# First loads, first weight units and the last dense chunk in a new order, in a two-layer decoder trunk

### What does this kernel compute?

```python
def swiglu(h, w_gate, w_up, w_down):
    return (jax.nn.silu(h @ w_gate) * (h @ w_up)) @ w_down

for layer in range(DEPTH):
    h = rmsnorm(x, mix_norm_w[layer])
    x = x + hybrid_mixer(h, w_in[layer], ..., w_out[layer], cos, sin)
    h = rmsnorm(x, ffn_norm_w[layer])
    if layer % 2 == 0:
        x = x + swiglu(h, dense_w_gate[i], dense_w_up[i], dense_w_down[i])
    else:
        x = x + moe_swiglu(h, moe_router[i], moe_w_gate[i], moe_w_up[i], moe_w_down[i])
return rmsnorm(x, final_norm_w)
```

### What was edited?

At the start, SyncE issues the loads in the order: first half of x, the identity part of the constants (with a semaphore of its own), the norm weights (until now the first load of ScalarE's own queue), second half of x, and then the weight units; the rest of the constants goes behind the first two weight units. ScalarE and VectorE split unit 0 before they evict the first half of the transposed x, and unit 1 before the second half. TensorE does 10 matmuls on zeros before the first transposition and 8 after it, and transposes the second half of x only after the products of unit 0 with the first half.

In the dense block the last chunk is taken apart. The loop runs five times instead of six. The sixth chunk's two down units stand behind the up products of the seventh chunk. The seventh chunk's `turn` stands between these two down units, and its result goes to buffers of its own, `last_hi` and `last_lo`. The last two down products (`deep_pair`) come after both.

```diff
+        last_hi = place("last_hi", [P, 4, SEQ], F32R)
+        last_lo = place("last_lo", [P, 4, SEQ], F32R)
...
         @block.sync
         def _(sp):
-            for t in range(2):
-                sp.dma_start(res[:, t, :], x[0, t * P:(t + 1) * P, :]).then_inc(x_in[t], 16)
-            sp.dma_start(cst[:], consts).then_inc(consts_in, 16)
+            sp.dma_start(res[:, 0, :], x[0, 0:P, :]).then_inc(x_in[0], 16)
+            sp.dma_start(cst[:, 0:P], consts[:, 0:P]).then_inc(ident_in, 16)
+            sp.dma_start(norm_w[:], mix_norm_w[0:1, :].partition_broadcast(P)).then_inc(norm_w_in, 16)
+            sp.dma_start(res[:, 1, :], x[0, P:2 * P, :]).then_inc(x_in[1], 16)
...
                     if layer == 0 and c == 1:
 
+                        sp.dma_start(cst[:, P:], consts[:, P:]).then_inc(consts_in, 16)
...
+            with sp.Fori(0, FCH - 2) as i:
+                up_then_gate(DENSE0 + 2, i * 512, i)
                 for h in range(2):
                     load(DENSE0 + 6 + h, deep_unit(down, i * 512 + h * 2 * P), i)
+            up_then_gate(DENSE0 + 32, (FCH - 2) * 512, 0)
             for h in range(2):
-                load(DENSE0 + 38 + h, wide_unit(up, h * 512, (FCH - 1) * 512))
+                load(DENSE0 + 36 + h, wide_unit(up, h * 512, (FCH - 1) * 512))
+            for h in range(2):
+                load(DENSE0 + 38 + h, deep_unit(down, (FCH - 2) * 512 + h * 2 * P))
             for h in range(2):
                 load(DENSE0 + 40 + h, deep_unit(down, (FCH - 1) * 512 + h * 2 * P))
...
+                pe.wait_ge(ident_in, 16)
                 pe.wait_ge(normed, 2 * q + t + 1)
...
+                if q == 0:
+                    keep_warm(10)
                 turn_normed(q, 0)
                 if q:
                     pe.wait_ge(res_added, 2 * q)
                 else:
-                    turn_normed(q, 1)
+                    keep_warm(8)
                 wait_split(pe, j, 0)
                 pe.wait_ge(xT_lo_ready, 4 * q + 2)
                 half_products(0, 0)
-                if q:
-                    turn_normed(q, 1)
+                turn_normed(q, 1)
                 wait_split(pe, j + 1, 0)
...
+                with pe.Fori(0, FCH - 2) as i:
+                    up_then_gate(DENSE0 + 2, i, i)
                     for h in range(2):
                         deep_unit(DENSE0 + 6 + h, dnT_hi, dnT_lo, 2 * h, SUMS, False, False, i)
+                up_then_gate(DENSE0 + 32, 0, FCH - 2)
                 for h in range(2):
-                    wide_unit(DENSE0 + 38 + h, xT_hi, xT_lo, 4 * h, [2, 3])
+                    wide_unit(DENSE0 + 36 + h, xT_hi, xT_lo, 4 * h, [2, 3])
+                deep_unit(DENSE0 + 38, dnT_hi, dnT_lo, 0, SUMS, False, False)
                 turn(FCH)
+                deep_unit(DENSE0 + 39, dnT_hi, dnT_lo, 2, SUMS, False, False)
                 pe.wait_ge(dnT_hi_ready, FCH)
                 pe.wait_ge(dnT_lo_ready, FCH)
-                deep_pair(DENSE0 + 40, dnT_hi, dnT_lo, 0, SUMS)
+                deep_pair(DENSE0 + 40, last_hi, last_lo, 0, SUMS)
...
+            split_hi(act, 0)
             turn_normed(0, 0)
-            split_hi(act, 0)
+            split_hi(act, 1)
             turn_normed(0, 1)
-            split_hi(act, 1)
             split_hi(act, 2)
...
+                step(DENSE0 + 32, 0, FCH - 2, DENSE0 + 34)
+                split_lo(dve, DENSE0 + 38)
+                split_lo(dve, DENSE0 + 39)
+                dve.wait_ge(unit_used, DENSE0 + 38)
+                activate(FCH)
+                split_lo(dve, DENSE0 + 40)
                 split_lo(dve, DENSE0 + 41)
-                dve.wait_ge(unit_used, DENSE0 + 40)
-                activate(FCH)
-                turn(FCH)
+                turn(FCH, last_hi, last_lo)
...
+            split_lo(dve, 0)
             turn_normed(0, 0)
-            split_lo(dve, 0)
+            split_lo(dve, 1)
             turn_normed(0, 1)
-            split_lo(dve, 1)
             split_lo(dve, 2)
```

More of the change, by code:

```diff
@@ L245, in hybrid_trunk_kernel @@
         norm_w_in = sem("norm_w_in")
+        ident_in = sem("ident_in")
         consts_in = sem("consts_in")
@@ L435, in _, with up_then_gate @@
                 load(DENSE0 + h, wide_unit(gate, h * 512, 0))
-            with sp.Fori(0, 6) as i:
+            def up_then_gate(n, col, r):
                 for h in range(2):
-                    load(DENSE0 + 2 + h, wide_unit(up, h * 512, i * 512), i)
+                    load(n + h, wide_unit(up, h * 512, col), r)
                 for h in range(2):
-                    load(DENSE0 + 4 + h, wide_unit(gate, h * 512, i * 512 + 512), i)
+                    load(n + 2 + h, wide_unit(gate, h * 512, col + 512), r)
+            with sp.Fori(0, FCH - 2) as i:
+                up_then_gate(DENSE0 + 2, i * 512, i)
                 for h in range(2):
                     load(DENSE0 + 6 + h, deep_unit(down, i * 512 + h * 2 * P), i)
+            up_then_gate(DENSE0 + 32, (FCH - 2) * 512, 0)
             for h in range(2):
-                load(DENSE0 + 38 + h, wide_unit(up, h * 512, (FCH - 1) * 512))
+                load(DENSE0 + 36 + h, wide_unit(up, h * 512, (FCH - 1) * 512))
+            for h in range(2):
+                load(DENSE0 + 38 + h, deep_unit(down, (FCH - 2) * 512 + h * 2 * P))
             for h in range(2):
@@ L799, in turn, with up_then_gate @@
                     last.then_inc(dnT_ps, 1)
-                with pe.Fori(0, 6) as i:
+                def up_then_gate(n, r, i):
                     for h in range(2):
-                        wide_unit(DENSE0 + 2 + h, xT_hi, xT_lo, 4 * h, [2, 3], i)
+                        wide_unit(n + h, xT_hi, xT_lo, 4 * h, [2, 3], r)
                     pe.wait_ge(dn_silu, i + 1)
-                    wide_unit(DENSE0 + 4, xT_hi, xT_lo, 0, [0, 1], i)
+                    wide_unit(n + 2, xT_hi, xT_lo, 0, [0, 1], r)
                     turn(i + 1)
-                    wide_unit(DENSE0 + 5, xT_hi, xT_lo, 4, [0, 1], i)
+                    wide_unit(n + 3, xT_hi, xT_lo, 4, [0, 1], r)
                     pe.wait_ge(dnT_hi_ready, i + 1)
                     pe.wait_ge(dnT_lo_ready, i + 1)
+                with pe.Fori(0, FCH - 2) as i:
+                    up_then_gate(DENSE0 + 2, i, i)
                     for h in range(2):
                         deep_unit(DENSE0 + 6 + h, dnT_hi, dnT_lo, 2 * h, SUMS, False, False, i)
+                up_then_gate(DENSE0 + 32, 0, FCH - 2)
                 for h in range(2):
-                    wide_unit(DENSE0 + 38 + h, xT_hi, xT_lo, 4 * h, [2, 3])
+                    wide_unit(DENSE0 + 36 + h, xT_hi, xT_lo, 4 * h, [2, 3])
+                deep_unit(DENSE0 + 38, dnT_hi, dnT_lo, 0, SUMS, False, False)
                 turn(FCH)
+                deep_unit(DENSE0 + 39, dnT_hi, dnT_lo, 2, SUMS, False, False)
                 pe.wait_ge(dnT_hi_ready, FCH)
                 pe.wait_ge(dnT_lo_ready, FCH)
-                deep_pair(DENSE0 + 40, dnT_hi, dnT_lo, 0, SUMS)
+                deep_pair(DENSE0 + 40, last_hi, last_lo, 0, SUMS)
             def route():
@@ L835, in route @@
                 keep_warm(14)
+                pe.wait_ge(consts_in, 16)
                 pe.wait_ge(chosen_ready, 1)
@@ L918, in experts @@
                 expert(NEXP - 1, True)
-            pe.wait_ge(consts_in, 16)
             pe.wait_ge(zeros_set, 1)
@@ L943, in load_norm_w @@
                 act.dma_start(norm_w[:], weights[q].partition_broadcast(P)).then_inc(norm_w_in, 16)
-            load_norm_w(0)
             chain = Chain(scalar_chain, act)
@@ L1091, in silu, with turn @@
                     run(dn_sil[:], ps[:, 0:2, :], ACT.Silu).then_inc(dn_silu, 1)
-                def turn(i):
+                def turn(i, o=dnT_hi):
                     act.wait_ge(dnT_ps, i)
-                    run(dnT_hi[:].rearrange("p k (t n) -> p t k n", t=2),
+                    run(o[:].rearrange("p k (t n) -> p t k n", t=2),
                         ps[:, 2:4, :].rearrange("p t (k n) -> p t k n", k=4), ACT.Copy).then_inc(dnT_hi_ready, 1)
@@ L1112, in dense @@
                 split_hi(act, DENSE0 + 41)
-                turn(FCH)
+                turn(FCH, last_hi)
             def experts(base, done):
@@ L1464, in activate, with turn @@
                     v.tensor_tensor(dn_act[:], dn_sil[:], ps[:, 2:4, :], ALU.mult).then_inc(hidden_ready, 1)
-                def turn(i):
+                def turn(i, hi=dnT_hi, lo=dnT_lo):
                     dve.wait_ge(dnT_hi_ready, i)
@@ L1469, in turn @@
                         tok = slice(t * P, t * P + P)
-                        last = v.tensor_tensor(dnT_lo[:, :, tok],
+                        last = v.tensor_tensor(lo[:, :, tok],
                                                ps[:, 2 + t, :].rearrange("p (k n) -> p k n", k=4),
-                                               dnT_hi[:, :, tok].bitcast(F32), ALU.subtract)
+                                               hi[:, :, tok].bitcast(F32), ALU.subtract)
```

(19 more changed lines are left out.)

### What does the profiler show before the change?

One profiled execution on the slowest core, in us unless ns is written; L12 is line 12 of the kernel. 1 busy time (PEld: TensorE's weight loads), 2 busy tenths in 40 slices (PEclk: granted clock), 3 DMA queues, 4 the chain that ended last, 5 costly groups with the idle time before them and its releaser, 6 DMA issues.

```text
span 1827.1 us, 22923 instructions
## 1 busy us (share of the span) xinstructions
PE 1787.5 (98%) x8459; PEld 1469.8 (80%) x8459; DVE 1319.3 (72%) x940; ACT 1060.4 (58%) x810; POOL 0.8 (0%) x7
## 2 busy tenths in 40 slices
PE   7999999999989999999999999999999999999996
PEld 5887887888867988878888888888888888888885
DVE  6554555444465545658888888888888888888886
ACT  4444444334343444447767777677777677677774
POOL 0000000000000000000000000000000000000000
PEclk9999999999999899989999999999999999999999
DMA  9444554555534445649999999989899999899990
GB/s 336 147 139 140 183 200 165 199 184 184 190 132 151 139 140 205 248 179 347 367 341 356 367 330 366 365 326 379 334 344 364 339 364 368 322 365 358 325 341 25
DMA packets 207190, 486.68 MB, mean 266 GB/s; under 512 B 8572, under 2 KB 8740, under 8 KB 207140
## 3 DMA queue, kind: packets, MB, share of 16 engines
q1 hardware_dynamic: 206420, 483.41, 73.5%
q10 hardware_dynamic: 720, 2.62, 0.4%
HBM read 484.96 MB, written 1.05 MB: 266 GB/s over the span
## 4 chain that ended last, share of the span: by engine, by line
PE 97%; DVE 1%; ACT 1%; issue 0%; DMA 0%; DVEq 0%; ACTq 0%
PE ps L502 30%; PE ps L503 29%; PE ps L504 29%; PE ps L550 3%; PE ps L851 1%; PE ps L850 1%; PE ps L627 1%; PE ps L630 0%; PE ps L912 0%; PE ps L913 0%; DVE w_lo L380 0%; DVE wide L1251 0%; PE ps L555 0%; DMA res<-in_x_dram 0%; PE ps L714 0%
## 5 line engine op out<-in xcount | busy, mean ns | idle before, releaser
L380 DVE TENSOR_TENSOR w_lo<-raw,w_hi 128x2048 fp32r<-128x2048 f32 x290 | 661.4, 2290 | 268.5 <-ACT w_hi L374 265.8
L374 ACT ACTIVATE w_hi<-raw 128x2048 fp32r<-128x2048 f32 x290 | 552.6, 1917 | 296.0 <-PE ps L504 294.4
L380 DVE TENSOR_TENSOR w_lo<-deep,w_hi 128x2048 fp32r<-128x2048 f32 x168 | 382.4, 2290 | 72.0 <-ACT w_hi L374 70.0
L374 ACT ACTIVATE w_hi<-deep 128x2048 fp32r<-128x2048 f32 x168 | 319.2, 1919 | 96.4 <-PE ps L504 96.2
L502 PE MATMUL ps<-w_hi,ex_hi 128*128 128x512 f32 x896 | 355.9, 397 | 0.0
L504 PE MATMUL ps<-w_hi,ex_lo 128*128 128x512 f32 x896 | 350.2, 391 | 0.0
L503 PE MATMUL ps<-w_lo,ex_hi 128*128 128x512 f32 x896 | 349.8, 390 | 0.0
L502 PE MATMUL ps<-w_hi,xT_hi 128*128 128x512 f32 x672 | 267.2, 398 | 7.4 <-DVE xT_lo L1258 4.2
L503 PE MATMUL ps<-w_lo,xT_hi 128*128 128x512 f32 x672 | 264.0, 393 | 0.0
L504 PE MATMUL ps<-w_hi,xT_lo 128*128 128x512 f32 x672 | 263.6, 392 | 0.0
L504 PEld LDWEIGHTS ps<-w_hi,ex_lo 128*128 128x128 f32 x896 | 168.6, 188 | 36.1
(11 more groups left out here) (211 smaller groups left out, 1592.3 us busy)
## 6 DMA issues: line engine op xcount, KB each, us to landing
raw<-in_w_in_dram SPq DMA_DIRECT2D x60, 1024.0 KB, 5.1
deep<-in_moe_w_gate_dram SPq DMA_DIRECT2D x56, 1024.0 KB, 6.4
deep<-in_moe_w_up_dram SPq DMA_DIRECT2D x56, 1024.0 KB, 6.7
raw<-in_moe_w_up_dram SPq DMA_DIRECT2D x56, 1024.0 KB, 6.7
raw<-in_moe_w_down_dram SPq DMA_DIRECT2D x56, 1024.0 KB, 5.5
raw<-in_moe_w_gate_dram SPq DMA_DIRECT2D x56, 1024.0 KB, 6.9
deep<-in_moe_w_down_dram SPq DMA_DIRECT2D x56, 1024.0 KB, 6.0
raw<-in_dense_w_gate_dram SPq DMA_DIRECT2D x14, 1024.0 KB, 5.0
```

The source lines that it names most:

```text
L374: nc.scalar.activation(w_hi[:, j % SPLIT, :], unit, ACT.Copy).then_inc(hi_ready, 1)
L380: nc.vector.tensor_tensor(w_lo[:, j % SPLIT, :], source(j)[0], w_hi[:, j % SPLIT, :].bitcast(F32), ALU.subtract).then_inc(lo_ready, 1)
```

### What were the times without the change?

| what | value |
|---|---|
| median of three executions | 1828.59 us (1828.51 to 1829.33) |
| span of the profiled execution | 1827.1 us |
| TensorE busy with matmuls | 1787.5 us, 98% of the span |
| VectorE busy | 1319.3 us, 72% |
| ScalarE busy | 1060.4 us, 58% |
| share of TensorE in the chain that ended last | 97% |
| mean DMA rate | 266 GB/s |

### Did it help?

The edit hardly moved the run time (-0.28%).

| | before | after |
|---|---|---|
| median | 1828.59 us (1827.50 to 1829.48, 7 executions) | 1824.90 us (1819.86 to 1826.16, 7 executions) |
| span of the profiled execution | 1827.1 us | 1823.8 us |
| mean granted clock of that execution | 0.984 | 0.981 |

The ratio of after to before is 0.9972, with a 95% interval of 0.9962 to 0.9981. The kernel became faster by 3.7 us in the medians and by 3.3 us in the two profiled executions. The seven times of after stand in two groups, five from 1823.9 to 1826.2 us at a mean clock of 0.981, and two at 1819.9 and 1820.9 us at 0.985 and 0.984.

What follows compares the result with a forecast made beforehand. TensorE was taken to bound the kernel (busy 98% of the span). The dense block's 5.5 us and the start's 1.0 us made 6.5 us, so 1822.1 us, with 1819.8 to 1825.0 us for 8 times in 10.

Steps and rivals of the forecast that it cites:

- The dense term: End of dense block: both TensorE waits vanish, 3.8 us, and the low clock behind them, 1.7 us; together 5.5 us.
- The start: Kernel start: first product 1.3 us earlier, transposes cost 1.1 us, zero matmuls save 0.8 us; sum 1.0 us gained.
- The first: Kernel start: unit 0 in by about 10.4 us, first product near 15.9 us instead of 17.24 us, 1.3 us earlier.
- The second term: Kernel start: the second half's transposes now lie between products and cost 1.1 us.
- The third: Kernel start: low clock cost 1.6 us; zero matmuls may save it, counted half, 0.8 us.
- The rival of the forecast: First products wait for loads, clock falls at layer 1 crossing, giving back 1.7 us and more: 1829.5 us; no separate chance.

### Why was the prediction right, and which term was not?

**The main cause.** The gain comes from the end of the dense block. The seventh and last chunk's transposition now stands between the two down units of the sixth, so TensorE has work where it had waited for the last activation and its eviction. With that part alone the first residual addition behind the dense block comes 5.85 us earlier (6.01 us less the 0.16 us by which this execution was ahead at its first product). The whole took 1819.2 us, 9.4 us less than before; in the trace 4.9 us of this arise later, in the routing of layer 1, and are not the change's (see the total below). With the new start alone the same addition comes 1.64 us later. Together they make 4.2 us, and the change measured 4.18 us there and 3.7 us in the medians.

**The dense term, forecast 5.5 us, measured 5.85 us.** The forecast was that TensorE's two waits of 1.31 and 2.49 us at the last activation and its eviction vanish, and with them the low clock of 4 us that followed. All of it happened. The split between waits and clock was tested on the kernel before by filling both waits with matmuls on zeros: the granted clock behind them was 1.00 instead of 0.58 and the addition came 1.65 us earlier (1.12 us, by an execution that was 0.53 us behind up to the waits), against 1.7 us forecast. The waits were sized a little low: 3.8 us is the idle time between the records, but counted from one matmul's start to the next one's they cost 1.47 and 2.79 us, 4.26 us together. Sum 5.9 us.

**The start, forecast as a gain of 1.0 us, was a loss of 1.6 to 1.7 us. This step failed.** It had three terms. The first was that unit 0, the first weight unit, would be in by about 10.4 us and the first product start at 15.9 us instead of 17.24 us. Unit 0's split began at 12.42 us and the first product at 18.00 us. The estimate went by bytes, and a load counts as landed only when the last of its sixteen completion signals has come. The load of the norm weights, one row copied to 128 partitions, was moved ahead of unit 0 into the same queue. Its signals came 3.0 us apart (5.42 to 8.39 us), and the lag stayed in the loads behind it: the first signal of unit 0 came at 10.17 us, near the forecast, and the last at 12.40 us, where it had come at 12.38 us before the change. With that load put back on ScalarE's queue, and nothing else changed, unit 0's signals came between 9.93 and 10.59 us, its split began at 10.61 us and the first product at 16.19 us, close to the forecast. Even then the start is only 0.3 us ahead of the kernel before where the units are split between 27 and 55 us, as the transposes between the products cost most of what the earlier first product gives. With unit 0 late, splitting first put the low part of x behind the low part of unit 0: with the old order of the splits the first product came at 16.82 us, but TensorE then waited 5.30 us for unit 1, and between 27 and 55 us that kernel was 4.1 us behind the change. The second term, 1.1 us for the second half's transposes between products, was about right: they take 1.09 us by their record and hold the products up by 0.84 us. With the 0.76 us of the first product this makes the 1.6 us. The third, that matmuls on zeros save 0.8 us of the low clock over the first products, did not come: the low clock stayed equally long, 0.52 over 3.4 us after and 0.51 over 3.2 us before, and the first twelve products took 4.37 us with the zero matmuls, 4.56 us without them and 4.45 us in the kernel before.

**The rival of the forecast, that the clock falls at the crossing to layer 1 instead.** It did fall there, to 0.55 from 524 to 528 us, and cost about 0.1 us (a lead of 4.18 us ahead of it and 4.11 us behind it), since TensorE had waited 1.3 us in that crossing before and the slower products filled that wait. So the rival had the clock right and its price of 1.7 us wrong.

**The total.** 1822.1 us was forecast and 1824.9 us measured, 2.8 us more; the start's term was off by 2.7 us. The measured median lies 0.1 us inside the forecast's upper bound of 1825.0 us, with three of the seven executions above that bound, so that it lies inside is partly luck: the width of the range took up a start that came out with the wrong sign. At the addition behind the dense block the gain is 4.2 us, and in the traces 0.8 us of it go at the kernel's very end under a lower clock (0.50 instead of 0.67). That 2.8 and 2.7 us agree so well is chance too, since executions of one kernel differ by more: those of after lie at 1820 to 1821 us and at 1824 to 1826 us. In the traces of different kernels the largest such difference is in the routing stretch behind layer 1's mixer (router products, matmuls on zeros and the choice of experts): from the mixer's last residual addition to the first one of the experts it is 152.0 us with the dense part alone and 157.0 us in the kernel after, by how long the clock is low there. That the two faster executions of the change are of the 152 us kind is argued from their mean clock (0.985 and 0.984 against 0.981) and not shown, since they were not traced.

### What carries over to other kernels?

Look for the last pass of a loop that has lost the work which hides its latency inside the loop: keeping back one piece of independent work of the pass before to stand around it was worth 5.9 us here, and a little over a quarter of that (1.65 us) was the clock that fell behind the idle time. Before moving a load forward for need, look at how it lands, and not only at its bytes: here a row copied to 128 partitions, put ahead in the one queue, made unit 0 land 1.8 us later than with this load in a second queue. Size a wait from one matmul's start to the next one's, as records of neighbours overlap. Compare small changes at a mark shortly behind them, ahead of any stretch whose clock differs between traces, and not by whole times, where the executions of one kernel differ by more than the change.

### What did the runs show of the hardware?

- A load of 512 KB that copies one 4 KB row to 128 partitions was slow and uneven when it stood in one queue with the others. From 3.75 to 6.0 us the DMA engines moved 161 GB/s (share 0.41) in the kernel after and 194 to 262 GB/s in the five other traces of that form; in the four traces with this load in ScalarE's queue they moved 330 to 373 GB/s. The last completion signal of unit 0, behind it, came at 11.43 to 12.46 us in the first form and, with the same loads in SyncE's queue but this one, at 10.59 us. The Trainium skill, "DMA: Bandwidth & Descriptors", section "Queues, rings and completion order", says that the queues of SyncE and ScalarE each have a ring on the same 16 engines and that an engine takes turns between the rings that have work. The trace agrees as far as the rates go: with the load in the second queue the share was 0.98, so the other queue's loads filled what it left idle. Why the load itself is slow and uneven was not tested.
- Idle time lowered the clock for what followed: with the two waits of the last chunk filled, the granted clock behind them was 1.00 instead of 0.58. But stretches that the profile shows as busy had a low clock too: in layer 0's attention TensorE was busy 29.94 of 30 us at a granted clock of 0.89. How much low clock a stretch gets differs between traces in which its code is the same but for one wait: in the routing stretch the time lost to it (length times what the granted clock lacks to 1.00) was 6.8 us in the traces of before and after, 8.5 us with the start alone and 1.7 us in four others, and one kernel's executions ran from 1817.5 to 1825.4 us. The Trainium skill, "TensorE: Matmul & The Clock Gate", section "What's actually happening", says that the chip's observation of activity runs freely and does not start anew with a kernel. The spread within one kernel agrees with that, but no run here shows it to be the cause.
- Zero matmuls meant to hold the clock can stand in the way. At low clock 14 of them took 6.13 us and held a ready matmul back by 3.35 us (797.34 to 800.69 us); in the trace where the clock was back earlier it was 1.72 us.
- Ahead of the first change of clock in a trace, the clock shown can be wrong. Without zero matmuls it is shown as 1.00 from 17.0 to 20.4 us, but the products start 0.43 us apart there, as they do at a shown clock of 0.50, and 0.23 us apart from 20.9 us on.
